# A decoder layer on eight cores: the slot order of the mixer, softmax weights turned on TensorE, output projections moved up, the last norm by halves

## The chip, the cores and the metric

One Trainium2 chip, eight cores, the same program on each; every core takes one of the eight prompt sequences (2048 tokens) and 16 of the 128 sampled tokens. Weights are shared and nothing is exchanged between cores. The metric is the device time in microseconds (us) of the slowest core. A run's own time lies a little above that core's span from first to last instruction.

## What is computed

One hybrid decoder layer, post-norm with residual scaling: a SwiGLU half step, two mixers in parallel behind gates, a second SwiGLU half step, each followed by a layer norm.

```python
hp = layer_norm(ALPHA * hp + 0.5 * swiglu(hp, ffn1_w_up[l], ffn1_w_down[l]), ln1_g[l], ln1_b[l])
mp, kp, vp, sp = prompt_mixers(hp, w_in[l], attn_sinks[l], rel_bias, ...)
hp = layer_norm(ALPHA * hp + mp, ln2_g[l], ln2_b[l])
hp = layer_norm(ALPHA * hp + 0.5 * swiglu(hp, ffn2_w_up[l], ffn2_w_down[l]), ln3_g[l], ln3_b[l])
...
p = jnp.exp(s - m); p = p / (p.sum(-1, keepdims=True) + jnp.exp(sink - m))
o = jnp.einsum('bnhgqs,bnshd->bnqhgd', p.astype(v.dtype), v)
...
scores = jnp.einsum('bnihd,bnjhd->bnhij', q, k) * dmask
inner = jnp.einsum('bnhij,bnjhe->bnihe', scores, v)
s_final, s_prev = lax.scan(step, s0, u)
merged = jax.nn.sigmoid(ga) * (o_attn @ w_attn_out) + jax.nn.sigmoid(gb) * (r @ w_ret_out)
```

The first mixer is sliding-window attention (window 128, eight heads, two key heads, a sink and a bias per head) in blocks of 128 queries; the second is retention with rotary q and k, in chunks of 128, with a state carried from chunk to chunk. The sampled tokens go through the same layer with a cache and a state given.

## The kernel before, in words

The program is written by hand, engine by engine: `pe_prog`, `act_prog`, `dve_prog`, `pool_prog` and `sp_prog` each list one engine's instructions in order, and named semaphores are the only ties between them (`e.wait_ge(sem("d_E"), s + 1)` waits until DVE has raised `d_E` so often). Nothing reorders the work: an instruction that waits holds everything behind it on its engine.

The 2064 tokens of a core are 17 tiles (16 of 128, one of 16) in five column groups (512, 512, 512, 256, 272). The stages, in order:

- **First half step.** `pe_unit` computes the gate and up halves of one 128-column block j for one group (16 matmuls, 110 units in all), ACT applies silu, DVE multiplies (L1362). Ahead of the fourth unit PE, ACT and DVE set up the bias from small constants that SP loads first (L391 to L397, PE L1081 and L1082). `pe_down` then projects down tile by tile, and DVE norms each tile (`dve_ln`).
- **Sixteen slots**, one for each 128-token block s. In a slot PE computes the attention scores of block s (`pe_scores`, L875, into PSUM banks 0 to 3), some transposed q and k projections for a later group (`pe_ct`, L853, banks 4 and 5), P times V of block s-2 (`pe_PV`, bank 6), then the projections of block s: retention v (`pe_proj_vr`, L927, bank 2), q and k (`pe_proj_qk`, L934, banks 0 and 1), the retention gate (`pe_proj_gr`, L941, bank 3), attention v (`pe_proj_v`, L950). Between them stand the retention matmuls of block s-1: `pe_U` (L885, the state's update), `pe_rs` (L895, scores) and `pe_ro` (L903 and L905, output), and from slot 8 on two `pe_state` (L991) for the sampled tokens. DVE masks the scores out of PSUM (`dve_E`: the masked copy L1404 frees the banks and raises `d_E`; then bias, maximum, sink), scales the exponentials (`dve_P`), rotates q and k (`dve_rot`, L1442 and L1443), masks the retention scores (`dve_scm`, L1422), gates (`dve_sgr`, L1488), adds up the state (`dve_S`, L1432), masks the turned softmax weights (`dve_PT`, L1449 and L1450) and takes the statistics of the head norm. The softmax weights Pb are turned by a DMA transpose into the tile PT (`sp_PT`, L518), the rotated q and k likewise (`sp_qkT`, L508). The first projection behind the scores, L927, waits for `d_E`; the next slot's scores wait for `d_rot`, `a_vr` and `d_sgr`.
- **Gates.** Forty gate blocks (`pe_gate`: four groups of matmuls each); behind those named in `WO_AT` one tile's output projection follows (`pe_wo`, L1043), with its norm on DVE, its cast on ACT and a DMA transpose into hT, 17 tiles in all. `order_gates` lists this order, with the first 16 units of the second half step at its end, and every engine walks that list.
- **Second half step**, as the first. Units 16 on (the first of group 4) wait until all 17 tiles of hT are there.

## Time and profile before

| what | value |
| --- | --- |
| median of 3 runs | 1524.64 us (1524.18 to 1524.67) |
| the profiled execution's own time | 1526.24 us |
| its span, slowest of 8 cores (core 0) | 1524.7 us |
| spans of the cores | 1511.6 to 1524.7 us |
| PE busy | 1410.4 us, 93% of the span |
| DVE, ACT, POOL busy | 46%, 23%, 19% |

A profile row gives an engine, a source line, an operation with its tiles and shape; the busy time is the union of the instructions' durations. The granted clock of TensorE (PEclk) is shown as a share of 2.4 GHz and has two levels, 1.2 and 2.4 GHz; a mean of 0.88 is a mix of both. In a row of idle time the arrow names what came last before the engine could go on.

### The profile page before, as it was taken

Reading aid. Unit: us, or ns where it says so; the run is one execution under the profiler, and the core shown is the slowest. Engines: PE = TensorE matmul, PEld = TensorE weight load, DVE = VectorE, ACT = ScalarE, POOL = GpSimd, SP = SyncE. Lnnn points to the kernel's source line nnn. Section 1 sums busy time; section 2 is a strip of 40 time slices with the busy share of each in tenths; the row PEclk is TensorE's granted clock in tenths of the full one; section 3 lists DMA queues with packets and bytes.
Section 4 is the critical chain, followed back from the end, with each engine's and each line's share of the span. In section 5 each row is a group of like instructions: output and inputs, shape, how many; then the busy total and the mean of one; then the engine's idle time right before and its main releaser. Section 6 shows DMA issues by size and latency. Waiting matters only on the chain.

```text
span 1524.7 us, 21933 instructions; the slowest of 8 cores (1511.6 to 1524.7 us)
## 1 busy us (share of the span) xinstructions
PE 1410.4 (93%) x7759; PEld 738.6 (48%) x7759; DVE 702.4 (46%) x1165; ACT 347.9 (23%) x859; POOL 288.3 (19%) x312
## 2 busy tenths in 40 slices
...
GB/s 153 64 164 63 49 63 83 56 30 116 183 170 184 48 61 62 61 71 69 64 53 163 162 82 98 105 178 65 117 89 110 117 111 139 53 116 99 111 110 56
DMA packets 122763, 150.54 MB, mean 99 GB/s; under 512 B 81912, under 2 KB 85760, under 8 KB 122368
## 3 DMA queue, kind: packets, MB, share of 16 engines
...
q8 instruction: 64, 1.05, 0.3%
q14 instruction: 43, 0.35, 0.1%
...
## 4 chain that ended last, share of the span: by engine, by line
PE 85%; DVE 9%; issue 2%; DMA 2%; ACT 1%; POOL 0%; DVEq 0%; POOLq 0%; ACTq 0%; SPq 0%
PE ps L802 40%; PE ps L821 21%; PE ps L1043 4%; PE ps L934 4%; PE ps L927 3%; PE ps L1007 3%; PE ps L1012 3%; PE ps L1023 2%; PE ps L1028 1%; DVE E L1404 1%; PE ps L991 1%; DMA hT<-xT 1%; DVE PTm L1450 1%; PE ps L941 1%; DVE PTm L1449 1%
## 5 line engine op out<-in xcount | busy, mean ns | idle before, releaser
L802 PE MATMUL ps<-hT,wup 128*128 128x512 bf16 (+2 forms) x3520 | 620.1, 339 | 24.9 <-DMA hT<-xT 17.8
L802 PEld LDWEIGHTS ps<-hT,wup 128*128 128x128 bf16 x3520 | 345.4, 98 | 298.6 <-issue 29.0
L1362 DVE TENSOR_TENSOR actT<-sg,ps 128x512 bf16<-128x512 f32 (+2 forms) x220 | 128.5, 584 | 457.4 <-ACT sg L1153 457.0
L821 PE MATMUL ps<-wdn,actT 128*128 128x512 bf16 (+1 forms) x1496 | 323.8, 379 | 3.8 <-DVE actT L1362 2.5
L821 PEld LDWEIGHTS ps<-wdn,actT 128*128 128x128 bf16 (+1 forms) x1496 | 145.1, 97 | 182.4 <-issue 6.9
L1153 ACT ACTIVATE sg<-ps 128x512 f32<-128x512 f32 (+2 forms) x220 | 113.3, 515 | 507.3 <-PE ps L802 505.9
L600 POOL TENSOR_TENSOR mvt<-mvt,cst 128x1 f32<-128x1 f32 x51 | 59.0, 1157 | 478.2 <-DVE mvt L1380 478.2
L1373 DVE SCALAR_TENSOR_TENSOR xr<-ps,xr 128x1024 f32<-128x1024 f32 (+1 forms) x34 | 41.6, 1224 | 129.5 <-PE ps L821 129.5
L927 PE MATMUL ps<-w1b,hT 128*128 128x512 bf16 x128 | 44.9, 514 | 33.7 <-DVE E L1404 33.7
L718 POOL TENSOR_TENSOR mT<-ma,tb 128x512 bf16<-128x512 f32 (+2 forms) x40 | 51.3, 1284 | 101.2 <-DVE tb L1500 83.9
L934 PE MATMUL ps<-w1b,hT 128*128 128x512 bf16 x256 | 65.0, 412 | 0.0
L1007 PE MATMUL ps<-hT,gw 128*128 128x512 bf16 (+2 forms) x320 | 62.4, 338 | 0.9 <-ACT vtok L1224 0.9
L1012 PE MATMUL ps<-hT,gw 128*128 128x512 bf16 (+2 forms) x320 | 62.4, 338 | 0.6 <-ACT tb L1239 0.6
L1043 PE MATMUL ps<-wo,mT 128*128 128x512 bf16 (+1 forms) x272 | 61.5, 379 | 0.0
L587 POOL DMA_DIRECT2D wup<-f1u x22 | 12.0, 556 | 220.5 <-PE ps L802 219.7
L1391 DVE SCALAR_TENSOR_TENSOR xr<-xr,mvt,lnb 128x1024 f32<-128x1024 f32 (+1 forms) x34 | 43.7, 1284 | 18.3 <-POOL mvt L600 18.3
L645 POOL TENSOR_TENSOR stS<-stS,cst 128x512 f32<-128x512 f32 x16 | 16.6, 1038 | 181.4 <-DMA stS<-st 165.6
L1161 ACT CAST hb<-xr 128x1024 bf16<-128x1024 f32 (+1 forms) x17 | 17.8, 1045 | 142.9 <-DVE xr L1391 107.8
L1188 ACT ACTIVATE E<-E,sm 128x128 f32<-128x128 f32 x128 | 49.6, 395 | 3.1 <-DVE sm L1416 3.0
L1496 DVE SCALAR_TENSOR_TENSOR ma<-ta,ps 128x512 f32<-128x512 f32 (+2 forms) x40 | 23.3, 582 | 52.9 <-PE ps L1023 33.2
L681 POOL TENSOR_TENSOR qk<-rA,rB 128x512 bf16<-128x512 f32 x16 | 20.3, 1270 | 141.0 <-DVE rB L1443 141.0
L1376 DVE BATCH_NORM_STATS2 stt<-xr 128x6 f32<-128x512 f32 (+1 forms) x68 | 43.7, 684 | 3.5
...
## 6 DMA issues: line engine op xcount, KB each, us to landing
...
```

Of the source, the lines that this page charges most:

```text
L600: e.tensor_tensor(out=mvt[:, 3:4], in0=mvt[:, 2:3], in1=cst[:, C_MH:C_MH + 1], op=ALU.pow).then_inc(sem("g_rstd"), 1)
L718: e.tensor_tensor(out=mT[g][:, dt, 0:n], in0=ma[v % 2][:, 0:n], in1=tb[v % 2][:, 0:n], op=ALU.add).then_inc(sem("g_m"), 1)
L802: ins = e.matmul(ps[:, b + half, 0:n], lhsT=wup[(j + 2) % 6][:, kc, half, :], rhs=hT[g][:, kc, :], start=(kc == 0), stop=(kc == 7))
L821: ins = e.matmul(ps[0:n, 2 * (i % 3) + dh, :], lhsT=actT[g][:, j, lc:lc + n], rhs=wdn[:, j, dh * 512:(dh + 1) * 512], start=(j == 0), stop ...
L927: ins = e.matmul(ps[:, 2, :], lhsT=hT[g][:, kc, lc:lc + 128], rhs=w1b[:, kc, 1152:1664], start=(kc == 0), stop=(kc == 7))
L934: ins = e.matmul(ps[:, b, :], lhsT=hT[g][:, kc, lc:lc + 128], rhs=w1b[:, kc, 128 + b * 512:640 + b * 512], start=(kc == 0), stop=(kc == 7))
L1007: ins = e.matmul(ps[:, 0, 0:n], lhsT=gw[dt][:, kc, :], rhs=hT[g][:, kc, :], start=(kc == 0), stop=(kc == 7))
L1012: ins = e.matmul(ps[:, 1, 0:n], lhsT=gw[dt][:, 8 + kc, :], rhs=hT[g][:, kc, :], start=(kc == 0), stop=(kc == 7))
L1043: ins = e.matmul(ps[0:n, 4 + dh, :], lhsT=mT[g][:, kc, lc:lc + n], rhs=wo[:, kc, dh * 512:(dh + 1) * 512], start=(kc == 0), stop=(kc == 7))
L1153: e.activation(out=sg[u % 3][:, 0:n], in_=ps[:, 2 * pair_of(f, u), 0:n], func=AF.Silu).then_inc(sem("a_silu"), 1)
L1188: e.activation(out=E[s % 2][:, h, :], in_=E[s % 2][:, h, :], func=AF.Exp, bias=sm[:, s % 2, 1, h:h + 1], accum_out=sm[:, s % 2, 2, h:h + 1])
L1362: e.tensor_tensor(out=actT[g][:, j, :], in0=sg[u % 3][:, 0:n], in1=ps[:, 2 * pair_of(f, u) + 1, 0:n], op=ALU.mult).then_inc(sem("d_act"), 1)
```

## The change

The order within a slot is changed on PE, DVE, ACT and POOL, the softmax weights are turned by eight TensorE transposes into PSUM bank 5 (`pe_PT`) in place of a DMA transpose, the maximum is taken negated (one small DVE operation fewer), 14 output projections stand among the gates where 13 stood, the constants are loaded behind the first group's input and used after seven units where it was three, and the last tile's norm is done by column halves.

PE in one slot (s = 5), from the end of PV to the first retention output; ps is PSUM, w1b the projection weights, hT the input; before:

```order
L916 MATMUL ps<-PTm_117,vtok_113 64x512
L927 MATMUL ps<-w1b_98,hT_44 128x512 x8
L885 MATMUL ps<-vrb_111,qk_108 128x128 x4
L895 MATMUL ps<-qkT_110 128x128 x4
L934 MATMUL ps<-w1b_98,hT_44 128x512 x16
L941 MATMUL ps<-w1b_98,hT_44 128x512 x8
L903 MATMUL ps<-vrb_111,scm_119 128x128
L905 MATMUL ps<-Sb_129,qkT_110 128x128
```

and now, from the end of PV to the end of the slot:

```order
L928 MATMUL ps<-PTm_118,vtok_114 64x512
L946 MATMUL ps<-w1b_99,hT_44 128x512 x16
L896 MATMUL ps<-qkT_111 128x128 x4
L935 MATMUL ps<-w1b_99,hT_44 128x512 x8
L953 MATMUL ps<-w1b_99,hT_44 128x512 x8
L886 MATMUL ps<-vrb_112,qk_109 128x128 x4
L917 MATMUL ps<-identb_64,Pb_117 128x128 x8
L962 MATMUL ps<-w1b_99,hT_44 128x128 x8
```

The q and k projection (16 matmuls) now comes first behind the wait for the masked copy, the state's update U comes after all three wide projections, the eight transposes of Pb follow it, and the retention output stands behind the scores of the next slot.

DVE in the same slot, from the scaling of the exponentials to the small softmax sums; before:

```order
L1483 TENSOR_TENSOR Pb_116<-E_106,sm_75 128x1024
L1422 TENSOR_TENSOR scm_119<-ps,mg_131 128x512
L1442 TENSOR_TENSOR rA_104<-ps,rot_136 128x1024
L1443 TENSOR_TENSOR rB_105<-ps,rot_136 128x1024
L1488 SCALAR_TENSOR_TENSOR sgr_121<-sgr_121,ps 128x512
L1432 TENSOR_TENSOR Sst_127<-Sg_128,ps 128x512
L1449 TENSOR_TENSOR PTm_117<-PT_118,trib_65 128x1024
L1450 TENSOR_TENSOR PTm_117<-PT_118,trib_65 128x1024
L1455 BN_STATS gst_72<-ps 128x6 x4
```

and now:

```order
L1537 TENSOR_TENSOR Pb_117<-E_107,sm_76 128x1024
L1495 TENSOR_TENSOR rA_105<-ps,rot_136 128x1024
L1496 TENSOR_TENSOR rB_106<-ps,rot_136 128x1024
L1475 TENSOR_TENSOR scm_119<-ps,mg_131 128x512
L1485 TENSOR_TENSOR Sst_127<-Sg_128,ps 128x512
L1542 SCALAR_TENSOR_TENSOR sgr_120<-sgr_120,ps 128x512
L1503 TENSOR_TENSOR PTm_118<-ps,trib_65 128x1024
L1504 TENSOR_TENSOR PTm_118<-ps,trib_65 128x1024
L1509 BN_STATS gst_73<-ps 128x6 x4
```

The rotation moves ahead of the retention mask, the state's sum ahead of the gate, and the two mask operations on the softmax weights read PSUM where they read the tile PT.

PE where the last output projection stands among the units of the second half step (the 16-row one is tile 16; hT_46 is group 3, hT_47 group 4); before:

```order
L802 MATMUL ps<-hT_45,wup_59 128x512 x16
L1043 MATMUL ps<-wo_156,mT_155 16x512 x16
L802 MATMUL ps<-hT_46,wup_56 128x256 x16
L802 MATMUL ps<-hT_46,wup_57 128x256 x16
L802 MATMUL ps<-hT_46,wup_58 128x256 x16
L802 MATMUL ps<-hT_46,wup_59 128x256 x16
L802 MATMUL ps<-hT_47,wup_56 128x272 x16
```

and now:

```order
L1056 MATMUL ps<-wo_156,mT_155 16x512 x16
L801 MATMUL ps<-hT_45,wup_57 128x512 x16
L801 MATMUL ps<-hT_45,wup_58 128x512 x16
L801 MATMUL ps<-hT_45,wup_59 128x512 x16
L801 MATMUL ps<-hT_46,wup_56 128x256 x16
L801 MATMUL ps<-hT_46,wup_57 128x256 x16
L801 MATMUL ps<-hT_46,wup_58 128x256 x16
L801 MATMUL ps<-hT_46,wup_59 128x256 x16
L801 MATMUL ps<-hT_47,wup_56 128x272 x16
```

Three more units of 512 columns lie between the last output projection and the first unit of group 4.

The diff, cut to its core (the renumbered columns of the small softmax tile, the sampled tokens' copies of it and the unchanged context are left out):

```diff
 GEND = [max(i for i, x in enumerate(GORD) if x[0] == g) for g in range(NG)]
-WO_AT = [11, 13, 15, 17, 19, 21, 23, 26, 29, 31, 34, 37, 39]
+WO_AT = [11, 13, 15, 17, 19, 21, 23, 25, 27, 29, 31, 33, 36, 39]
 CT_PRO = [(0, c) for c in range(5)]
...
         def sp_prog(e):
+            e.wait_ge(sem("ld_xT0"), 32)
             e.dma_start(out=cst[:], in_=consts_d).then_inc(sem("ld_set"), 16)
...
                     sp_mixer_first(e)
+                if stage == 2 and i == NT - 1:
+                    for dh in range(2):
+                        e.wait_ge(sem("d_last"), dh + 1)
+                        e.dma_start(out=yp[c0:c0 + n, dh * 512:dh * 512 + 512], in_=xr(stage, i)[:, dh * 512:dh * 512 + 512]
+                                    ).then_inc(sem("st_last"), 16)
+                    continue
                 e.wait_ge(sem("d_h"), ln_no(stage, i) + 1)
...
                 e.tensor_tensor(out=qk[s % 2][:, :, 64:128], in0=rA[:, :, 1, :], in1=rB[:, :, 0, :], op=ALU.add).then_inc(sem("g_rot"), 1)
+                if s >= 1:
+                    pool_Sg(e, s - 1)
...
                     done += 1
-            for u in range(3 * (NT - done) + 4):
+            for u in range(NINT):
                 o.append(("up", u))
...
                                        start=(j == 0), stop=(j == NJ - 1))
+                    if f == 1 and i == NT - 1 and dh == 0:
+                        ins.then_inc(sem("p_last"), 1)
                 ins.then_inc(sem("p_dn"), 1)
...
                     e.wait_ge(sem("a_v"), s)
-                if bank == 5 and s > SMP_SLOT + 2:
-                    e.wait_ge(sem("a_sqT"), 1)
+                if bank == 5 and s >= 2:
+                    e.wait_ge(sem("d_PT"), s - 1)
             for kc in range(8):
...
             ins.then_inc(sem("p_ro"), 1)
+        def pe_PT(e, k):
+            e.wait_ge(sem("d_P"), k + 1)
+            e.wait_ge(sem("a_ct"), ct_until(min(k + 1, 15)))
+            if k == SMP_SLOT + 1:
+                e.wait_ge(sem("a_sqT"), 1)
+            if k == 0:
+                e.wait_ge(sem("t_hT"), 16 * NT)
+            for i in range(8):
+                ins = e.transpose(out=psT16[5][:, i * 128:(i + 1) * 128], in_=Pb[:, i, :], identity=identb[:])
+            ins.then_inc(sem("p_PT"), 1)
         def pe_PV(e, k):
...
+            for kc in range(8):
+                ins = e.matmul(ps[:, 2, :], lhsT=hT[g][:, kc, lc:lc + 128], rhs=w1b[:, kc, 1152:1664], start=(kc == 0), stop=(kc == 7))
+            ins.then_inc(sem("p_vr"), 1)
+        def pe_proj_qk(e, s):
+            g, lc = place(s)
             e.wait_ge(sem("d_E"), s + 1)
...
-            for kc in range(8):
-                ins = e.matmul(ps[:, 2, :], lhsT=hT[g][:, kc, lc:lc + 128], rhs=w1b[:, kc, 1152:1664], start=(kc == 0), stop=(kc == 7))
-            ins.then_inc(sem("p_vr"), 1)
-        def pe_proj_qk(e, s):
-            g, lc = place(s)
...
-            for u in range(3):
+            for u in range(7):
...
+            e.wait_ge(sem("d_act"), 4)
...
-            for u in range(3, NU):
+            for u in range(7, NU):
...
                 pe_scores(e, s)
+                if s >= 2:
+                    pe_ro(e, s - 2)
+                if s == SMP_SLOT + 2:
+                    pe_sampled_qkT(e)
                 for _ in CT_SLOT[s]:
                     pe_ct(e, nct)
                     nct += 1
                 if s >= 2:
                     pe_PV(e, s - 2)
+                pe_proj_qk(e, s)
+                if s >= 1:
+                    pe_rs(e, s - 1)
                 pe_proj_vr(e, s)
+                if s >= ST_SLOT:
+                    pe_state(e, 2 * (s - ST_SLOT))
+                pe_proj_gr(e, s)
                 if s >= 1:
                     pe_U(e, s - 1)
-                    pe_rs(e, s - 1)
-                if s >= ST_SLOT:
-                    pe_state(e, 2 * (s - ST_SLOT))
-                pe_proj_qk(e, s)
+                    pe_PT(e, s - 1)
                 if s >= ST_SLOT:
                     pe_state(e, 2 * (s - ST_SLOT) + 1)
-                pe_proj_gr(e, s)
-                if s >= 1:
-                    pe_ro(e, s - 1)
                 pe_proj_v(e, s)
-                if s == SMP_SLOT + 2:
-                    pe_sampled_qkT(e)
+            pe_ro(e, 14)
             for what, i in order_gates():
                 if what == "gate":
                     pe_gate(e, i)
                     if i == 0:
                         pe_PV(e, 14)
                     if i == 1:
+                        pe_rs(e, 15)
                         pe_U(e, 15)
-                        pe_rs(e, 15)
+                        pe_PT(e, 15)
                     if i == 2:
...
             for h in range(8):
-                if h == 7:
+                if h == 4:
+                    act_vr(e, s)
+                    if s >= 2:
+                        act_Sb(e, s - 1)
                     act_tg(e, s)
...
             e.wait_ge(sem("d_S"), s)
+            if s >= 3:
+                e.wait_ge(sem("p_ro"), s - 1)
             e.copy(out=Sb[s % 2][:], in_=Sst[:]).then_inc(sem("a_Sb"), 1)
...
                     act_on(e, s - 2)
-                act_vr(e, s)
                 act_exp(e, s)
...
-                if s >= 1:
-                    act_Sb(e, s)
...
+        def dve_last(e, own):
...
+            h = xr(2, i)
...
+            for dh in range(2):
+                c = slice(dh * 512, dh * 512 + 512)
+                if dh == 0:
+                    e.wait_ge(sem("p_last"), 1)
+                else:
+                    e.wait_ge(sem("p_dn"), 2 * NT)
+                own.done(e.scalar_tensor_tensor(out=h[:, c], in0=ps[:, 2 * (i % 3) + dh, :], scalar=CS, in1=h[:, c], op0=ALU.mult, op1=ALU.add))
+                own.wait()
+                own.done(e.bn_stats(out=stt[:, dh, :], in_=h[:, c]))
+            own.wait()
+            own.done(e.bn_aggr(out=mvt[:, 0:2], in_=stt[:, :, :].rearrange("p a b -> p (a b)")))
+            own.wait()
+            e.tensor_scalar(out=mvt[:, 2:3], in0=mvt[:, 1:2], scalar1=EPS_EFF, scalar2=None, op0=ALU.add).then_inc(sem("d_var"), 1)
+            own.done(e.scalar_tensor_tensor(out=h[:], in0=h[:], scalar=mvt[:, 0:1], in1=lnw[0][:], op0=ALU.subtract, op1=ALU.mult))
+            own.wait()
+            e.wait_ge(sem("g_rstd"), k + 1)
+            for dh in range(2):
+                c = slice(dh * 512, dh * 512 + 512)
+                e.scalar_tensor_tensor(out=h[:, c], in0=h[:, c], scalar=mvt[:, 3:4], in1=lnw[1][:, c], op0=ALU.mult, op1=ALU.add
+                                       ).then_inc(sem("d_last"), 1)
         def dve_down(e, f, own):
             for i, t in enumerate(DOWN):
+                if f == 1 and i == NT - 1:
+                    dve_last(e, own)
+                    return
                 e.wait_ge(sem("p_dn"), f * NT + i + 1)
...
-            own.done(e.tensor_reduce(out=q[:, 0, :], in_=x[:], axis=AX.X, op=ALU.max))
...
-            own.done(e.tensor_tensor(out=q[:, 0, :], in0=q[:, 0, :], in1=sinkb[:], op=ALU.max))
...
-            e.tensor_tensor(out=q[:, 4, :], in0=sinkb[:], in1=q[:, 0, :], op=ALU.subtract)
-            e.tensor_scalar(out=q[:, 1, :], in0=q[:, 0, :], scalar1=-1.0, scalar2=None, op0=ALU.mult).then_inc(sem("d_max"), 1)
+            own.done(e.tensor_reduce(out=q[:, 0, :], in_=x[:], axis=AX.X, op=ALU.max, negate=True))
...
+            own.done(e.tensor_tensor(out=q[:, 1, :], in0=q[:, 0, :], in1=nsink[:], op=ALU.min))
...
+            e.tensor_tensor(out=q[:, 4, :], in0=sinkb[:], in1=q[:, 1, :], op=ALU.add).then_inc(sem("d_max"), 1)
         def dve_scm(e, k):
             e.wait_ge(sem("p_rs"), k + 1)
             if k == 0:
                 e.wait_ge(sem("ld_mg"), 16)
+            else:
+                e.wait_ge(sem("p_ro"), k)
...
         def dve_PT(e, k):
-            e.wait_ge(sem("t_PT"), 16 * (k + 1))
+            e.wait_ge(sem("p_PT"), k + 1)
             if k:
                 e.wait_ge(sem("p_PV"), k)
-            e.tensor_tensor(out=PTm[:, 0, :, :], in0=PT[:], in1=trib[:, 0, :].unsqueeze(1).to_broadcast([128, 8, 128]), op=ALU.mult)
-            e.tensor_tensor(out=PTm[:, 1, :, :], in0=PT[:], in1=trib[:, 1, :].unsqueeze(1).to_broadcast([128, 8, 128]), op=ALU.mult).then_inc(sem("d_PT"), 1)
+            pt = psT16[5].rearrange("p (h q) -> p h q", q=128)
+            e.tensor_tensor(out=PTm[:, 0, :, :], in0=pt, in1=trib[:, 0, :].unsqueeze(1).to_broadcast([128, 8, 128]), op=ALU.mult)
+            e.tensor_tensor(out=PTm[:, 1, :, :], in0=pt, in1=trib[:, 1, :].unsqueeze(1).to_broadcast([128, 8, 128]), op=ALU.mult).then_inc(sem("d_PT"), 1)
         def dve_stats(e, k, own):
...
+            for u in range(4):
+                dve_unit(e, 0, u)
...
+            e.tensor_scalar(out=nsink[:], in0=sinkb[:], scalar1=-1.0, scalar2=None, op0=ALU.mult)
...
-            for u in range(NU):
+            for u in range(4, NU):
                 dve_unit(e, 0, u)
             dve_down(e, 0, own)
             for s in range(16):
                 if s >= 2:
-                    dve_gn(e, s - 2, own)
+                    dve_stats(e, s - 2, own)
                 if s >= 1:
                     dve_rec(e, s - 1, own)
+                if s >= 2:
+                    dve_gn(e, s - 2, own)
                 dve_E(e, s, own)
                 if s >= 1:
                     dve_P(e, s - 1)
+                dve_rot(e, s)
+                if s >= 1:
                     dve_scm(e, s - 1)
-                dve_rot(e, s)
+                    dve_S(e, s - 1)
                 dve_sgr(e, s)
                 if s >= 1:
-                    dve_S(e, s - 1)
                     dve_PT(e, s - 1)
-                    dve_stats(e, s - 1, own)
                 if s == SMP_SLOT:
                     dve_sampled_rot(e)
                 if s == SMP_SLOT + 2:
                     dve_sampled_dot(e, own)
+            dve_stats(e, 14, own)
+            dve_rec(e, 15, own)
             dve_gn(e, 14, own)
-            dve_rec(e, 15, own)
             dve_P(e, 15)
```

## Rows read from the trace of the kernel before

**Rows 1.** Who waited for whom: us in total, times, longest; the whole run

```profile
DVE rA L1442 <- PE ps L934: 45.9, 16, 5.8
...
PE ps L927 <- DVE E L1404: 33.7, 15, 2.9
...
PE ps L895 <- DMA qkT<-qk: 4.4, 1, 4.4
```

**Rows 2.** Stretches: us, each engine's busy us (count), PEclk; slots 2 to 15, 9, 12

```profile
533.60:793.50 259.90, 199.40 (x1224) 108.31 (x1225) 200.08 (x368) 130.60 (x442) 88.00 (x76) 0.88 0.33 63
662.00:678.70 16.70, 14.36 (x108) 8.95 (x109) 13.87 (x27) 9.84 (x33) 5.77 (x6) 1.00 0.35 78
713.60:734.70 21.10, 15.83 (x84) 8.77 (x85) 13.85 (x27) 8.66 (x30) 5.76 (x6) 0.76 0.26 61
```

**Rows 3.** The chain that ended last (start, us, what) in slot 9

```profile
666.10 1.28 DVE E L1404
...
667.62 1.89 PE ps L927 x8
669.51 0.22 PE ps L885 x4
...
670.15 0.87 PE ps L991 x8
671.02 3.48 PE ps L934 x16
...
679.16 1.17 DVE PTm L1449
680.34 0.60 DVE PTm L1450
...
682.82 1.28 DVE E L1404
```

**Rows 4.** The same chain in slot 12

```profile
719.29 3.57 PE ps L927 x8
...
725.33 5.16 PE ps L934 x16
```

**Rows 5.** The page's costliest groups: busy, mean ns, idle before and its releaser

```profile
L927 PE MATMUL ps<-w1b,hT 128*128 128x512 bf16 x128 | 44.9, 514 | 33.7 <-DVE E L1404 33.7
...
L934 PE MATMUL ps<-w1b,hT 128*128 128x512 bf16 x256 | 65.0, 412 | 0.0
```

**Rows 6.** DVE in order of time (start, us), slots 8 and 9

```profile
657.95 1.23 DVE L1442 TENSOR_TENSOR rA<-ps,rot 128x1024 f32<-128x1024 f32 x1 [2.79 <-PE ps L934]
...
672.63 0.68 DVE L1422 TENSOR_TENSOR scm<-ps,mg 128x512 bf16<-128x512 f32 x1
```

**Rows 7.** PE at the start, in order of time

```profile
17.85 12.59 PE L802 MATMUL ps<-hT,wup 128*128 128x512 bf16 x48 [17.85 <-DMA hT<-xT]
...
32.07 4.26 PE L802 MATMUL ps<-hT,wup 128*128 128x512 bf16 x19 [0.70 <-ACT biasx L1248]
```

**Rows 8.** Loads of hT issued at 4.9 to 5.9 us: issue, time to landing

```profile
L596 POOL DMA_DIRECT2D hT<-xT x3: 580/587/596, 4.9 to 5.9; - x3
...
DMA to landing us min/median/max: 25.0/27.8/30.4
```

**Rows 9.** PE behind the last output projection, in order of time

```profile
1072.05 3.67 PE L802 MATMUL ps<-hT,wup 128*128 128x256 bf16 x32
...
1078.93 1.91 PE L802 MATMUL ps<-hT,wup 128*128 128x256 bf16 x16 [1.05 <-DVE actT L1362]
1085.92 4.46 PE L802 MATMUL ps<-hT,wup 128*128 128x272 bf16 x19 [5.08 <-DMA hT<-hb]
```

**Rows 10.** The chain that ended last, at the end of the run

```profile
1510.55 1.24 DVE xr L1373
...
1511.87 1.30 DVE stt L1376 x2
...
1515.44 1.28 DVE xr L1391
```

More of the change, by code:

```diff
@@ L512, in sp_rT @@
             e.dma_start_transpose(out=rT[:, :, k * 128:(k + 1) * 128], in_=rr[k % 2][:]).then_inc(sem("t_r"), 16)
-        def sp_PT(e, k):
-            e.wait_ge(sem("d_P"), k + 1)
-            if k:
-                e.wait_ge(sem("d_PT"), k)
-            e.dma_start_transpose(out=PT[:], in_=Pb[:].rearrange("p a b -> p (a b)")).then_inc(sem("t_PT"), 16)
         def sp_old_state(e, b):
@@ L931, in pe_proj_qk @@
             g, lc = place(s)
+            e.wait_ge(sem("d_E"), s + 1)
+            e.wait_ge(sem("t_hT"), 16 * (DOWN.index(s) + 1))
+            if s == 0:
+                e.wait_ge(sem("ld_w1b"), 128)
             for b in range(2):
@@ L1241, in act_prog @@
         def act_prog(e):
-            for u in range(3):
+            for u in range(7):
                 act_unit(e, 0, u)
@@ L1248, in act_prog @@
             e.copy(out=biasx[:], in_=ps[:, 7, 0:128]).then_inc(sem("set_done"), 1)
-            for u in range(3, NU):
+            for u in range(7, NU):
                 act_unit(e, 0, u)
@@ L1267, in act_prog @@
                 act_E(e, s)
+                if s == SMP_SLOT + 2:
+                    e.wait_ge(sem("p_sqT"), 1)
+                    e.copy(out=qkT32[:].rearrange("p a b -> p (a b)"), in_=ps[:, 5, 0:256]).then_inc(sem("a_sqT"), 1)
                 for _ in CT_SLOT[s]:
@@ L1273, in act_prog @@
                     act_on(e, s - 2)
-                act_vr(e, s)
                 act_exp(e, s)
                 act_v(e, s)
-                if s >= 1:
-                    act_Sb(e, s)
-                if s == SMP_SLOT + 2:
-                    e.wait_ge(sem("p_sqT"), 1)
-                    e.copy(out=qkT32[:].rearrange("p a b -> p (a b)"), in_=ps[:, 5, 0:256]).then_inc(sem("a_sqT"), 1)
                 if s == 12:
@@ L1299, in act_prog @@
                     if i == 0:
+                        act_Sb(e, 15)
                         act_on(e, 14)
@@ L1474, in dve_rec @@
             e.wait_ge(sem("a_exp"), s + 1)
-            own.done(e.tensor_tensor(out=q[:, 5, :], in0=q[:, 2, :], in1=q[:, 3, :], op=ALU.add))
+            own.done(e.tensor_tensor(out=q[:, 0, :], in0=q[:, 2, :], in1=q[:, 3, :], op=ALU.add))
             own.wait()
-            e.reciprocal(out=q[:, 5, :], in_=q[:, 5, :]).then_inc(sem("d_rec"), 1)
+            e.reciprocal(out=q[:, 0, :], in_=q[:, 0, :]).then_inc(sem("d_rec"), 1)
         def dve_P(e, s):
@@ L1481, in dve_P @@
             if s:
-                e.wait_ge(sem("t_PT"), 16 * s)
-            e.tensor_tensor(out=Pb[:], in0=E[s % 2][:], in1=sm[:, s % 2, 5, :].unsqueeze(2).to_broadcast([128, 8, 128]), op=ALU.mult
+                e.wait_ge(sem("p_PT"), s)
+            e.tensor_tensor(out=Pb[:], in0=E[s % 2][:], in1=sm[:, s % 2, 0, :].unsqueeze(2).to_broadcast([128, 8, 128]), op=ALU.mult
                             ).then_inc(sem("d_P"), 1)
```

27 lines of the change are left out of this document (12 added, 15 removed).

## The prediction

> **What bounds the kernel now.** I read four views in this order: the stretches by stage with their clock, the list of who waited for whom, the chain that ended last, and the rows in order of time where the change cuts in. PE is busy 93% of the span, so only three kinds of time can be won: PE's waits, PE time at the low clock level, and the two ends of the run.
>
> Nearly all of the first two lies in the slots. Slots 2 to 15 take 259.9 us with PE busy 199.4 us at a mean clock of 0.88 [rows 2]: 60.5 us of waiting. The waits name each other: PE stands 33.7 us before the first projection for DVE's masked copy, and DVE stands 45.9 us before the rotation for the q and k projection [rows 1]. That is one loop, and the chain shows it [rows 3]: masked copy (ends 667.38), v projection, U, retention scores, a state, q and k projection, then DVE's rotation, gate, state sum, the two mask operations, statistics, and the next masked copy at 682.82, 16.72 us after 666.10. Neither engine is full: in this slot, at full clock, PE is busy 14.36 us and DVE 13.87 us [rows 2].
>
> The low level comes on top. In slot 12, with a mean clock of 0.76, the same eight v matmuls take 3.57 us for 1.89 and the sixteen of q and k 5.16 us for 3.48, and the slot 21.1 us [rows 2 to 4]. Over all slots these two lines were busy 44.9 and 65.0 us [rows 5]; at the durations of slot 9 they would be 16 x 1.89 = 30.2 and 16 x 3.48 = 55.7. So the low level costs the loop 14.7 + 9.3 = 24 us. Once, the loop also waited 4.4 us for the DMA transpose of q and k [rows 1].
>
> **The slots, part by part.** I count from the end of the masked copy. On DVE, the retention mask starts 5.25 us later (667.38 to 672.63) [rows 3, 6], with bias, maximum and scaling done. Without the negation (about 0.1) the rotation may start at 5.15. The q and k projection now comes first on PE: 0.24 to be seen, 3.48 for it, so 3.7 us. DVE's wait is gone, covered by 1.4 us. The rotation is 2 x 1.23 = 2.45 [rows 6], the retention mask 0.68, the state sum and the gate likewise: 9.6 us.
>
> The two mask operations read PSUM now. Bounds: 0.60 each, as the second does today, and 1.23, as the rotation takes for as many elements out of PSUM [rows 3, 6]; I take 1.23, the row that reads PSUM, so 2.45 and 12.1 us. By the Trainium skill, VectorE: DVE Perf Modes, section on the perf-mode tier table, a two-tensor operation on 16-bit data runs twice as fast from SBUF but at the single rate once an operand is in PSUM; the row at 0.60 bears the first half out, and the sum by the rule is the one taken, against 28 us less over 14 slots if it ran at 0.60 and DVE alone decided. From the end of these operations to the next masked copy it is 682.82 - 680.94 = 1.88 us and the copy 1.28 [rows 3]. DVE's turn is 15.2 us.
>
> On PE the update U now stands behind all three projections: 0.24 + 3.48 + 0.22 (retention scores, as U) + 1.89 + 1.89 + 0.22 = 7.9 us, and with a state of 0.87 between (slots 8 to 15) 8.8 [rows 3]; some 0.2 to be seen. DVE is ready for the state sum at 5.15 + 2.45 + 0.68 = 8.3. So slots 2 to 7 go by DVE, 15.2 us, and slots 8 to 15 wait 0.7 us for U, 15.9 us. Together 6 x 15.2 + 8 x 15.9 = 218.4 us, against 259.9 - 24 - 4.4 = 231.5 before: **12.9 us**, and the **4.4 us**, since q and k are turned a whole slot ahead of their use.
>
> What is queued behind the new waits: ACT now evicts v, copies the state and waits for the gate projection in the middle of its eight exponentials, and the last four come behind. They end near 11.5 us (8.8 + 0.2 + 0.6 for the tanh, four at 0.4, the sums), and DVE asks for them at 13, so this costs nothing up to 1.5 us of lateness. The eight transposes need 0.44 us at 0.22 for four matmuls of that width, twice that at the low level [rows 3]; they fit behind U while DVE does the state sum and the gate. By the Trainium skill, TensorE: Matmul & The Clock Gate, Part 4, a 128x128 transpose took about 275 ns in a kernel; eight in a row at that price, an estimate, would be 2.2 us and delay the mask operations by 0.6 us a slot, 8 us in all. On SP the DMA of PT is gone. POOL's state scaling moves behind the rotation's sums and is needed a slot later. All of that I cost at nothing.
>
> The low level is the unknown. It follows PE's waiting. The new turn has 218.4 - (199.4 - 24 + 14 x 0.44) = 37 us of it before any loss, against 60.5. I let the 24 us shrink in that proportion, to **14.6 us, 9.4 us less**. Ends: 24 (no change) and 0 (slots 9 and 11 of today, with little waiting, have none).
>
> **The other parts.** *Output projections.* PE waits 5.08 us for the last tile of hT at the first unit of group 4 and 1.05 for DVE, which is still in that tile's norm; behind the wait 19 matmuls of 272 columns take 4.46 us where 32 of 256 take 3.67 [rows 9], that is 4.46 - 19 x 0.122 = 2.1 us at the low level. The transpose lands 13.9 us after the last output projection (1072.05 to 1085.92). Now three units of 512 columns lie between (16 matmuls at 0.215 each, 10.3 us) and four of 256 (7.3 us): 17.6 us, so all of it goes, **8.2 us**. The moved projection displaces PE work one for one. Ends: 5 and 9.
>
> *Start.* The constants no longer stand before the first input, so the first unit can begin earlier than 17.85. But the fifth unit needs the second group, whose second piece lands at 5.4 + 27.8 = 33.2 us [rows 8]; today it starts at 32.07 + 16 x 0.216 = 35.5. The gain stops at 2.3 us, and the set-up (30.44 to 32.07) [rows 7], which was ahead of that unit, comes after it: 2.3 - 1.6 = **0.7 us**. Ends: 2.5 to the good, 1.5 to the bad if the wait ahead of the fifth unit costs clock.
>
> *Last norm.* Half of the residual sum and of the statistics now runs under PE's last half: 0.62 + 0.65 = **1.3 us** [rows 10]. Ends 1.0 and 1.9 (a smaller last store).
>
> **Sum.** 12.9 + 4.4 + 9.4 + 8.2 + 0.7 + 1.3 = 36.9 us off the profiled execution's 1526.24, 1489.3. That execution lies 1.6 us above the median of 1524.64, so I expect a median of **1488 us**. About 0.2%, 3 us, is what a measurement of this kernel can tell from no change.
>
> **The rivals.**
> - *The low level stays* at 24 us: 1488 + 9.4 = 1497. For it: in slots 12 to 15 no transposed projection fills PE, and 2 to 3 us of waiting stay before the masked copy. Against: slots 8 to 11 become nearly full.
> - *The low level vanishes*: 1488 - 14.6 = 1473. For it: slot 9 lost nothing with 1.28 us of waiting.
> - *A new wait of about 2 us a slot* (U for the state, the second half of the exponentials behind the gate projection, or eight slow transposes): 14 x 2 = 28 us back, 1516. For it: S, the gate and the next scores now stand one behind the other on what PE does last; against: each has its slack above.
> - *Slower, by the clock*: PE sits at the low level for most of every slot. The loop now has 32 wide matmuls on PE between masked copy and U, where it had 24; each eight cost 3.57 - 1.89 = 1.68 us more there [rows 3, 4], 6.7 us a slot, 94 us over 14 slots. Against it stand the 17.3 us of the clean loop, the 24 us lost today and 10.2 us of the other parts, 51.5 us or 3.7 a slot: it decides from 18 of the 32 matmuls at the low level in every slot. All of them would give 1488 - 14.6 + 94 = 1567. Against: today's loss is 24 / 14 = 1.7 us a slot with more waiting.
> - *The change doesn't do what it says at the hand-over*: the last hT lands late all the same, 8.2 us back, 1496. Against: 17.6 - 13.9 = 3.7 us of slack.
>
> **How the numbers follow.** Forecast, 1480 to 1494: 0.43. The low level stays, or the hand-over fails: 0.24. It vanishes: 0.14. A new wait: 0.11. Slower: 0.08. The range 1469 to 1508 takes in the first three and the smaller new waits, with the bounds of the mask operations and of the ends of the run; it leaves out the slower case, the larger waits and a sliver below. Faster takes the first three cases and most of the new waits, 0.89; same 0.03 and slower 0.08 share the rest.
>
> **What would show it.** Right: L1495 no longer waits for PE; the wait before the first projection behind the scores falls from 33.7 to under 25 us; slots 8 to 11 near 16 us at a clock near 1.0; the mask operations at 1.2 us each; no wait for hT at the first unit of group 4; the first unit near 15 us, with a short wait before the fifth. Wrong: the slots' mean clock still below 0.9 with turns over 17 us; DVE standing before the state sum by more than 1 us, or ACT's last exponentials ending after DVE's statistics.

## The result, and the profile after

The changed kernel takes 1472.09 us (median of 4 runs, 1470.97 to 1474.38) beside 1524.64 us of the kernel before: a ratio of 0.9658, with a 95% interval of 0.9639 to 0.9677. The forecast was 1488 us, the range 1469 to 1508: faster, as forecast, and 16 us better. The profiled execution took 1470.97 us; its span is 1469.4 us on core 7, with a mean granted clock of 0.99 on every core. Runs that a disturbance lengthened (here one of the kernel before, 1785 us) are left out of the medians and ratios here and below.

I set the stages of the two traces beside each other (slowest core each, by the first row of each stage):

| stage | before, us | after, us | won | forecast |
| --- | --- | --- | --- | --- |
| up to the first scores | 507.75 | 507.11 | 0.6 | 0.7 |
| slots 0 and 1 | 25.82 | 24.95 | 0.9 | not counted |
| slots 2 to 15 | 259.94 | 216.48 | 43.5 | 26.7 |
| gates and second half step | 716.52 | 707.75 | 8.8 | 8.2 |
| behind the last matmul | 14.7 | 13.1 | 1.6 | 1.3 |

Everything but the slots came out within 1 us. For the gates and the second half step that is in part luck, as the row is that of the slowest cores: the seven others take 704.5 to 706.5 us, beside 716.1 to 717.4 before, 10 to 13 us less. So the slots are what has to be explained. Stretches of the changed kernel (us, busy time of PE, PEld, DVE, ACT, POOL with counts, granted clock, DMA share, GB/s): slots 2 to 15, then slots 6, 10 and 13.

```profile
532.06:748.54 216.48, 185.43 (x1341) 104.87 (x1341) 182.01 (x356) 132.41 (x447) 84.06 (x75) 0.96 0.33 59
599.39:613.16 13.77, 12.01 (x84) 6.15 (x85) 12.77 (x26) 9.38 (x33) 6.10 (x6) 1.00 0.18 37
656.21:670.79 14.58, 13.74 (x110) 8.63 (x108) 12.77 (x26) 9.61 (x33) 6.22 (x7) 1.00 0.31 71
699.94:716.25 16.31, 13.48 (x94) 7.56 (x93) 12.84 (x26) 8.97 (x33) 6.08 (x6) 0.90 0.26 64
```

Against [rows 2] the clock of these slots has gone from 0.88 to 0.96, and a slot without a loss lasts 13.77 or 14.58 us where the forecast had 15.2 and 15.9. The waits of PE and of DVE in the slots (us, times, longest) answer to [rows 1]:

```profile
PE ps L946 <- DVE E L1455: 17.2, 11, 2.6
PE ps L896 <- DMA qkT<-qk: 7.2, 1, 7.2
...
DVE Sst L1485 <- PE ps L886: 16.0, 14, 5.2
...
DVE rA L1495 <- PE ps L946: 4.6, 4, 1.5
```

DVE's wait before the rotation has gone from 45.9 us to 4.6, PE's wait for the masked copy from 33.7 to 17.2. New is DVE's wait for U, 16.0 us, 5.2 of it in slot 4; and the wait for the DMA transpose of q and k, which was to vanish, has grown from 4.4 to 7.2 us. DVE in order of time in slot 6, from one masked copy to the next, shows the turn:

```profile
602.41 1.31 DVE L1455 COPY_PREDICATED E<-pmask,ps 128x1024 f32<-128x1024 int32 x1
603.75 0.17 DVE L1524 SCALAR_TENSOR_TENSOR gmv<-gmv 128x4 f32<-128x4 f32 x1
...
608.55 1.22 DVE L1495 TENSOR_TENSOR rA<-ps,rot 128x1024 f32<-128x1024 f32 x1
609.68 1.22 DVE L1496 TENSOR_TENSOR rB<-ps,rot 128x1024 f32<-128x1024 f32 x1
610.82 0.68 DVE L1475 TENSOR_TENSOR scm<-ps,mg 128x512 bf16<-128x512 f32 x1
611.73 0.69 DVE L1485 TENSOR_TENSOR Sst<-Sg,ps 128x512 f32<-128x512 f32 x1 [0.23 <-PE ps L886]
612.34 0.68 DVE L1542 SCALAR_TENSOR_TENSOR sgr<-sgr,ps 128x512 f32<-128x512 f32 x1
612.93 0.68 DVE L1503 TENSOR_TENSOR PTm<-ps,trib 128x1024 bf16<-128x1024 bf16 x1
613.53 0.68 DVE L1504 TENSOR_TENSOR PTm<-ps,trib 128x1024 bf16<-128x1024 bf16 x1
614.43 0.89 DVE L1509 BATCH_NORM_STATS2 gst<-ps 128x6 f32<-128x128 f32 x4 [0.22 <-PE ps L906]
...
616.18 1.29 DVE L1455 COPY_PREDICATED E<-pmask,ps 128x1024 f32<-128x1024 int32 x1
```

The reader sees two things. The mask operations (L1503, L1504) take 0.68 us each out of PSUM, not 1.23. And the starts of operations that follow each other lie closer than their durations: 1.13 us for 1.22, 0.60 for 0.68. PE in slot 4 shows the stall, with the two wide projections behind it partly at the low level (3.62 and 2.35 us for 1.89):

```profile
577.59 0.58 PE L896 MATMUL ps<-qkT 128*128 128x128 bf16 x4 [7.22 <-DMA qkT<-qk]
577.97 3.62 PE L935 MATMUL ps<-w1b,hT 128*128 128x512 bf16 x8
581.39 2.35 PE L953 MATMUL ps<-w1b,hT 128*128 128x512 bf16 x8
```

The start and the hand-over, PE in order of time, answer to [rows 7, 9]: the first unit at 15.10, a short wait before the fifth (1.87 us; the row names DVE's product, in the trace of core 0 it is the load of the second group, 1.99 us), and behind the last output projection no wait at all where 5.08 us stood.

```profile
15.10 15.94 PE L801 MATMUL ps<-hT,wup 128*128 128x512 bf16 x64 [15.10 <-DMA hT<-xT]
32.91 10.52 PE L801 MATMUL ps<-hT,wup 128*128 128x512 bf16 x48 [1.87 <-DVE actT L1383]
...
1013.37 3.62 PE L1056 MATMUL ps<-wo,mT 128*16 128x512 bf16 x16
1016.92 48.28 PE L801 MATMUL ps<-hT,wup 128*128 128x512 bf16 x299
```

### The profile page after: what moved, and what is told of

Same layout as the page of the kernel before. It is cut to its first block, busy times and chain, and to the rows that moved or that the text cites. A ratio compares the mean times of both kernels' runs of the same rounds, so it can differ in the third digit from the quotient of the medians.

```text
span 1469.4 us, 22199 instructions; the slowest of 8 cores (1462.0 to 1469.4 us)
## 1 busy us (share of the span) xinstructions
PE 1395.8 (95%) x7887; PEld 735.4 (50%) x7887; DVE 680.1 (46%) x1152; ACT 349.6 (24%) x859; POOL 284.7 (19%) x312
## 4 chain that ended last, share of the span: by engine, by line
PE 89%; DVE 4%; DMA 3%; issue 2%; ACT 1%; POOL 0%; DVEq 0%; POOLq 0%; ACTq 0%; SPq 0%
PE ps L801 42%; PE ps L820 22%; PE ps L946 4%; PE ps L1056 3%; PE ps L1020 3%; PE ps L1025 3%; PE ps L935 2%; PE ps L953 2%; PE ps L1041 2%; PE ps L1036 2%; DMA hT<-hb 1%; PE ps L854 1%; DMA qkT<-qk 1%; DVE E L1455 1%; PE ps L1004 1%
## 5 line engine op out<-in xcount | busy, mean ns | idle before, releaser
L801 PE MATMUL ps<-hT,wup 128*128 128x512 bf16 (+2 forms) x3520 | 617.5, 338 | 18.8 <-DMA hT<-xT 15.1
L946 PE MATMUL ps<-w1b,hT 128*128 128x512 bf16 x256 | 61.2, 395 | 17.2 <-DVE E L1455 17.2
L946 PEld LDWEIGHTS ps<-w1b,hT 128*128 128x128 bf16 x256 | 24.7, 100 | 53.0 <-issue 28.3
L1412 DVE SCALAR_TENSOR_TENSOR xr<-xr,mvt,lnb 128x1024 f32<-128x1024 f32 (+1 forms) x33 | 42.4, 1284 | 17.1 <-POOL mvt L599 16.9
L1020 PEld LDWEIGHTS ps<-hT,gw 128*128 128x128 bf16 x320 | 31.0, 98 | 25.5 <-issue 1.0
```

Source lines behind the costliest of these rows:

```text
L801: ins = e.matmul(ps[:, b + half, 0:n], lhsT=wup[(j + 2) % 6][:, kc, half, :], rhs=hT[g][:, kc, :], start=(kc == 0), stop=(kc == 7))
L946: ins = e.matmul(ps[:, b, :], lhsT=hT[g][:, kc, lc:lc + 128], rhs=w1b[:, kc, 128 + b * 512:640 + b * 512], start=(kc == 0), stop=(kc == 7))
L1020: ins = e.matmul(ps[:, 0, 0:n], lhsT=gw[dt][:, kc, :], rhs=hT[g][:, kc, :], start=(kc == 0), stop=(kc == 7))
```

## The experiments

Times are medians; the ratio is to the kernel before on the same chip. The chips differ little: the median of the kernel before lies between 1524.3 and 1525.6 us on all that were used. The turn of a slot is the distance between two starts of its scores (the rows of L876 in the changed kernel):

| kernel | us | ratio, 95% | slot 4 | slots 5 to 7 | slots 9 to 11 |
| --- | --- | --- | --- | --- | --- |
| changed | 1472.1 | 0.9658 (0.9639 to 0.9677) | 24.0 | 13.8 | 14.6 |
| changed, again | 1472.4 | 0.9660 (0.9639 to 0.9680) | 24.3 | 13.8 | 14.6 |
| weights turned by DMA | 1475.6 | 0.9646 (0.9536 to 0.9755) | 14.9 | 14.4 to 16.8 | 15.1 |
| POOL's scaling earlier | 1468.8 | 0.9594 (0.9526 to 0.9662) | 19.0 | 14.2 | 14.6 |
| v projection first | 1477.5 | 0.9698 (0.9674 to 0.9721) | 17.1 | 14.6 | 14.6 to 15.1 |
| a third mask operation | 1485.4 | 0.9756 (0.9723 to 0.9788) | 21.6 | 14.6 to 16.3 | 15.4 |
| loads behind the sums | 1470.0 | 0.9650 (0.9622 to 0.9678) | 14.3 | 13.8, slot 5 20.7 | 14.6 |
| loads behind the sums, useless work | 1470.3 | 0.9653 (0.9591 to 0.9715) | 14.3 | 13.8, slot 5 19.3 | 14.6 |
| two buffers for qkT | 1462.4 | 0.9594 (0.9574 to 0.9614) | 14.7 | 13.8 | 14.6 |
| two buffers, scaling earlier | 1466.8 | 0.9626 (0.9605 to 0.9647) | 17.3 | 14.2 | 14.6 |
| loads behind POOL's product | 1461.8 | 0.9589 (0.9573 to 0.9605) | 14.3 | 13.8 | 14.6 |

**The output projections alone**, in the kernel before.

```diff
-WO_AT = [11, 13, 15, 17, 19, 21, 23, 26, 29, 31, 34, 37, 39]
+WO_AT = [11, 13, 15, 17, 19, 21, 23, 25, 27, 29, 31, 33, 36, 39]
...
-            for u in range(3 * (NT - done) + 4):
+            for u in range(NINT):
```

> The kernel before with one part of the change alone: the new places of the output projections and the three units of 512 columns behind them. My theory: PE's wait for the last tile of hT (5.08 us), the 1.05 us for the norm and the 2.1 us at the low clock level go, 8.2 us, so about 1516 us; the trace shows no wait for hT at the first unit of group 4. Rival: the time won there in the changed kernel came from elsewhere, or the wait moves to the next unit, and this stays at 1524 to 1525.

1512.6 us, ratio 0.9927 (0.9895 to 0.9959): 6 to 16 us won, with the 8.2 of the theory inside. On core 4 PE runs through behind the last output projection:

```profile
1041.01 3.62 PE L1043 MATMUL ps<-wo,mT 128*16 128x512 bf16 x16
1044.79 80.42 PE L802 MATMUL ps<-hT,wup 128*128 128x512 bf16 x489 [0.16 <-issue]
```

The term stands, but it is not all: on cores 4 to 7 the gates and the second half step take 704.3 to 705.9 us, where they took 716.1 to 717.0, so 10 to 13 us less. Gone too are waits of PE among the gates, 0.62, 0.90 and 0.74 us on core 0 before, which the forecast had not counted.

**Useless work where PE waited**, in the kernel before: the same output, six matmuls more in slots 3 to 15.

```diff
+                if s >= 3:
+                    pe_filler(e, s, 6)
                 pe_proj_vr(e, s)
```

> The kernel before with six useless matmuls of 512 columns (about 1.3 us) ahead of the v projection in slots 3 to 15, where PE stands 33.7 us in all for the masked copy. Theory: the low clock level comes from PE's standing, so useless work there takes away over half of the 24 us that it costs: 1505 to 1515 us, a mean clock of the slots above 0.93. Rival: the level follows something else (a stretch of the program, a limit on the sum of the work); then the clock stays at 0.88 and the time at 1524 to 1530.

1507.61 us (1505.79 to 1511.13), ratio 0.9847 (0.9777 to 0.9918). Work for nothing made the kernel 12 to 34 us faster by the interval. Slots 2 to 15 took 240 us for 259.9 on the slowest cores, at 0.95 for 0.88 [rows 2] (the row begins 0.9 us ahead of slot 2), and 234 to 240 for 249 to 260 over all cores:

```profile
532.06:773.00 240.94, 198.23 (x1280) 106.89 (x1304) 201.20 (x370) 132.34 (x446) 88.80 (x76) 0.95 0.34 68
```

Slots 9 and 11, which had no loss before, keep their 16.7 us (16.7 to 16.8); slots 12 to 14, which took 17.9 to 21.1 us on all eight cores, take 16.7 to 17.3. So the low level is what PE's standing costs, and not a property of these slots.

**The weights turned by DMA again**, in the changed kernel.

```diff
-                    pe_PT(e, s - 1)
...
-            pt = psT16[5].rearrange("p (h q) -> p h q", q=128)
+            pt = PT[:]
```

> The changed kernel with the softmax weights turned by DMA as before. Theory: the two mask operations then read SBUF and run beside POOL's work, at about 1.1 to 1.2 us each for the 0.68 us out of PSUM, and stand in the loop: 0.8 to 1.0 us a slot, 1483 to 1487 us in all. Rival one: this part brings nothing (the transfer was hidden and DVE has slack), 1471 to 1474. Rival two: the operations keep 0.68 us and the time comes from the wait for the transfer alone.

1475.59 us, less than forecast; the slots say why. The mask operations read SBUF again and take 1.27 and 0.96 us in the mean (rows by line: count, then busy us and mean ns):

```profile
L1512 DVE TENSOR_TENSOR PTm<-PT,trib 128x1024 bf16<-128x1024 bf16 x15 | 19.1, 1273 | 0.2 <-DMA PT<-Pb 0.2
...
L1513 DVE TENSOR_TENSOR PTm<-PT,trib 128x1024 bf16<-128x1024 bf16 x15 | 14.4, 960 | 0.0
```

A slot is 0.5 to 0.65 us longer (slots 6 and 9 to 11), and slots 5 and 7 lose clock as well, but the stall of slot 4 is not there (14.9 us for 24.0). Without that accident this part would, by this sum, be worth some 4 + 9 = 13 us, the size that the theory gave, hidden in the total. Why the transpose was in time here is told with slot 4 below.

**POOL's scaling of the state at its old place**, in the changed kernel.

```diff
                     pool_gn(e, s - 2)
+                    pool_Sg(e, s - 2)
...
-                if s >= 1:
-                    pool_Sg(e, s - 1)
```

> The changed kernel with POOL's scaling of the state at its old place, ahead of the rotation's sums. Theory: it then runs beside DVE's work behind the masked copy and slows it: the small operation of the norm goes from 0.17 back to 0.70 us, 0.5 us a slot on the path to the rotation, about 7 us: 1478 to 1480. Rival: I costed the move at nothing, and it is nothing: 1471 to 1474.

1468.76 us: faster, so the sum of the theory fell. Its mechanism did not: in DVE's order of time the small operation stands until POOL's scaling has ended at 616.49, 0.93 us for 0.17.

```profile
615.58 0.93 DVE L1524 SCALAR_TENSOR_TENSOR gmv<-gmv 128x4 f32<-128x4 f32 x1
```

and POOL beside it:

```profile
615.45 1.04 POOL L692 TENSOR_TENSOR Sg<-Sst,cst 128x512 f32<-128x512 f32 x1
```

Slots 5 to 7 are 0.45 us longer; slots 9 to 11 are not, as DVE's wait for U takes it up. What it won is slot 4: 19.0 us for 24.0 on the slowest cores, 15.0 to 15.3 on the seven others, where the changed kernel has 20.0 to 24.7. On the slowest core slots 2, 5 to 7 and 12 take that back, though (slots 2 to 14 last 198.4 us for 198.8), and its span is shorter by its gates and second half step, 704.7 us for 707.7; so this run alone does not show what the old place is worth; the pair with two buffers, below, says more.

**The v projection first**, in the changed kernel.

```diff
-                pe_proj_qk(e, s)
+                pe_proj_vr(e, s)
...
-                pe_proj_vr(e, s)
+                pe_proj_qk(e, s)
```

> The changed kernel with the v projection ahead of that of q and k, as before. Theory: q and k then end 0.24 + 1.73 + 3.61 = 5.6 us behind the masked copy, DVE is ready at 4.84, so it waits 0.8 us a slot and the loop is that much longer: 14 x 0.8 = 11 us, 1480 to 1486 us. Rival: DVE's wait for U (16.0 us in the changed kernel) takes it up, since U's end doesn't move with the order of the two: 1471 to 1475.

1477.45 us, between theory and rival. DVE stands 32.3 us before the rotation for 4.6, but no longer before the state sum at all; so slots 5 to 7 lose 0.9 us and slots 9 to 11 at most 0.5. Here too the stall hides a part: slot 4 is 6.9 us shorter (17.1 for 24.0), and without that the order is worth some 12 us, the theory's size, though a part of it is lost clock (slots 3, 12 and 14 at 0.89 to 0.90 for 1.00) and not the wait that the theory names.

```profile
DVE rA L1495 <- PE ps L946: 32.3, 16, 4.7
```

**A third mask operation**, in the changed kernel.

```diff
+            e.tensor_tensor(out=Pb[:], in0=pt, in1=cst[:, 0:128].unsqueeze(1).to_broadcast([128, 8, 128]), op=ALU.mult)
             e.tensor_tensor(out=PTm[:, 0, :, :], in0=pt, in1=trib[:, 0, :]...
```

> The changed kernel with a third mask operation, whose product nobody reads and whose second factor is fp32; it should take about 1.2 us, the sum by which I took the two mask operations too long (2 x 1.23 for 2 x 0.68, 1.1 us). Theory: these operations stand in the loop in every slot, as I reckoned: 14 x 1.2 = 17 us more, 1487 to 1490 us. Rival: the loop no longer goes through them (PE's chain decides), and less than half of it shows: 1472 to 1480.

1485.43 us: 13 us more, and 16 if slot 4 is left out, which is 2.4 us shorter here: the theory, and not the rival. Slots 5, 6 and 9 to 11 are 0.8 us longer, DVE's 0.22 us before the statistics covers some of the 1.13, and more slots lose clock. The rows by line also price what I had mis-sized: out of the same PSUM tile the product with an fp32 factor takes 1.22 us (L1503 here; the row shows the type of the first factor alone), with a bf16 factor 0.68.

```profile
L1503 DVE TENSOR_TENSOR Pb<-ps,cst 128x1024 bf16<-128x1024 bf16 x14 | 17.0, 1217 | 0.0
...
L1504 DVE TENSOR_TENSOR PTm<-ps,trib 128x1024 bf16<-128x1024 bf16 x14 | 9.5, 679 | 0.0
```

**The stall in slot 4.** First the gate weights' loads behind the sums, alone and with useless work in slots 12 to 15.

```diff
-                if s in (2, 4):
-                    pool_gw(e, s // 2 - 1)
...
                 e.tensor_tensor(out=qk[s % 2][:, :, 64:128], ...).then_inc(sem("g_rot"), 1)
+                if s in (2, 4):
+                    pool_gw(e, s // 2 - 1)
```

> The changed kernel with POOL's two loads of the gate weights (slots 2 and 4) issued behind the rotation's sums and not at the slot's head. Theory: the DMA transpose of q and k in slot 4 no longer runs beside the load, its wait of 7.2 us and the low clock behind it (some 2 us) go: 1462 to 1465 us. Rival: the transposes are late in any case, as they are still issued in the slot of their use, or the load meets another transfer: 1470 to 1474.

> The kernel with the later loads and eight useless matmuls of 512 columns (1.7 us) ahead of the projection of q and k in slots 12 to 15, where PE stands some 2 us for the masked copy. Theory: this keeps the clock in slots 13 and 15, where the projection took 5.30 us for 3.61: 2 to 3.4 us less than without them, 1459 to 1462. Rival: the useless work delays the projection by as much as it saves: 1463 to 1467.

1469.96 and 1470.33 us. The first went by its rival: slot 4 takes 14.3 us and slot 5 now 20.7, as the load meets the next transpose. The second keeps the clock: slots 12 to 14 take 14.6 us on all eight cores, where without it each core has one to three of them at 16 us and more. But on three cores PE then stands 3.3 to 6.5 us among the gates, its runs scatter from 1466.85 to 1475.76, and the two medians agree; whether it gains stays open.

Then two buffers for the transposed q and k, the same with POOL's scaling early, and the changed kernel as it is for a measure.

```diff
-        qkT = Z.alloc("qkT", [128, 8, 128], BF16)
+        qkT = [Z.alloc("qkT%d" % i, [128, 8, 128], BF16) for i in range(2)]
...
-                e.wait_ge(sem("p_ro"), k)
+                e.wait_ge(sem("p_rs"), k)
+            if k >= 2:
+                e.wait_ge(sem("p_ro"), k - 1)
```

> The changed kernel unaltered, on the chip of the next two, as their measure: every theory expects the 1471 to 1474 us seen before.

> The changed kernel with two buffers for the transposed q and k in the space that the DMA transpose of the softmax weights gave up, so that each DMA transpose is issued in the slot before its use, as I had taken it to be. Theory: the wait of 7.2 us in slot 4 goes, with some 2 us at the low clock level behind it: 1462 to 1466 us, and no wait for qkT in the trace. Rival one: the loop's slack already lay behind this wait (later loads of the gate weights took off 2 us only): 1469 to 1472. Rival two: the transposes now meet other DMA work in the middle of the slot and are late elsewhere: no gain.

> The same with POOL's scaling of the state back ahead of the rotation's sums. Theory: the loop runs from the masked copy through PE's projections to U, so the 0.7 us that this adds on DVE ahead of the state sum are hidden by its wait for U, and this equals the kernel with two buffers within 2 us. Rival: the 3 us by which this place beat the changed kernel are its own (POOL's sums come earlier, or the clock is better), and it comes out 2 to 4 us below the kernel with two buffers.

1472.36, 1462.39 and 1466.75 us. With two buffers the wait is down to 0.2 us. But the transposes are not issued a slot ahead even so: POOL's second sum ends only at the head of the next slot, and the issue in slot 6 comes 1.0 us behind the scores where it was 1.25. With the scaling early it is 4 us slower: 0.45 us in slots 5 to 7 each, and 2.6 us in slot 4, where the load was now issued 0.24 us ahead of the transpose. I had expected less than 2.

Last, one buffer, and the loads behind POOL's product for the retention output.

```diff
                     pool_r(e, s - 2)
+                if s in (2, 4):
+                    pool_gw(e, s // 2 - 1)
```

> The changed kernel with one buffer for qkT and the two loads of the gate weights issued behind POOL's product for the retention output, some 8 us into slots 2 and 4, when the DMA transpose of the slot's head has landed and the next is 6 us off. Theory: the wait in slot 4 comes only from a load of 0.79 MB being in flight while the transpose is, so it goes: 1461 to 1466 us, as with two buffers, whose transposes were issued only 0.3 to 0.8 us earlier in the slot. Rival: it was the second buffer that took the wait away, and the load, which took 10 to 14 us, now holds up the transpose at the head of slot 5: 1468 to 1473.

1461.83 us, ratio 0.9589 (0.9573 to 0.9605): with the two buffers the best of all, some 10 us below the changed kernel by one moved statement. Slot 4 takes 14.3 us on all eight cores, where the changed kernel has 20.0 to 24.7. The landing of the transposes between 540 and 600 us, from issue, here (minimum, median, maximum):

```profile
DMA to landing us min/median/max: 3.1/3.7/4.6
```

and in the changed kernel:

```profile
DMA to landing us min/median/max: 3.1/4.3/14.5
```

In the traces of slot 4 (slot 5 where said) the landing goes with the order of the two issues, and the wait follows it (us: load behind transpose, transpose from issue to landing, PE's longest wait for that transpose):

| kernel | load behind transpose | landing | wait |
| --- | --- | --- | --- |
| changed, twice | 0.15, 0.16 | 14.5, 15.8 | 7.2, 8.5 |
| a third mask operation | 0.13 | 11.6 | 4.1 |
| v first | 0.53 | 7.3 | 1.7 |
| by DMA; two buffers | 0.60; 0.77 | 7.6; 8.0 | none; 0.2 |
| loads behind POOL's product | 7.5 | 3.1 | none |
| before; scaling early; two buffers, scaling early | -0.18; -0.47; -0.24 | 10.1; 10.1; 10.3 | 4.4; 2.9; 2.8 |
| loads behind the sums, slot 5 | -0.70 | 11.1 | 4.3 |

With a lead of 0.5 to 0.8 us the transpose still lands some 4 us late, but PE waits 1.7 us at most. Where the load is issued after the landing, it takes 3.1 us.

## Why the prediction was right and wrong

By its own steps, with the clean turn of a slot from the table above (6 x 13.76 + 8 x 14.58 = 199.2 us for slots 2 to 15):

- **The loop's mechanism was right.** DVE's wait for q and k went, slots 5 to 7 go by DVE, slots 9 to 12 by U, which comes 0.8 us later there (0.7 forecast). DVE stands 1.03 us before the state sum in slots 10 to 12, so a sign that the prediction had named for being wrong (more than 1 us there) came true, just: DVE was ready sooner than it had reckoned. The order of the projections alone is worth 5 us in the total, some 12 beside the shorter stall.
- **The failed step is the size of the two mask operations**, "I take 1.23, the row that reads PSUM": they take 0.68 us, 0.60 from start to start. The row at 1.23 had fp32 operands; what I carried over as the price of PSUM was that of fp32. The third operation shows both prices on one tile. From the start of the first to the end of the second that is 1.28 us for the 2.45 of the forecast, most of the 1.44 us by which the clean turn is shorter. Beside this the rotation starts 4.83 us behind the end of the masked copy, not 5.15, and takes 2.27 us by its starts, not 2.45, as I had added durations; two waits of 0.2 us take some back. The forecast's "28 us less" for operations at 0.60 was reckoned wrong: 14 x 2 x 0.63 is 17.6. By the Trainium skill, VectorE: DVE Perf Modes, section on the perf-mode tier table, any PSUM operand sets a two-tensor operation to the single rate; the measured 0.68 us contradicts it, and the measurement decides. By the Trainium skill, VectorE: DVE Perf Modes, section Why PSUM operands drop a tier, a PSUM operand leaves 16-bit data the doubled rate and holds fp32 to the single one: with that the trace agrees, at 0.68 and 1.22 us.
- **"4.4 us, since q and k are turned a whole slot ahead of their use" was wrong.** The issue still waits for POOL's sums and for the retention output, at the slot's head; the wait is 7.2 us, 2.8 more. Nor was being issued late the cause of the wait: with the issue at the same place and the load moved there is none. The load beside it is the cause. In the kernel before the load stood 0.18 us ahead of that transpose, which landed after 10.1 us; that its 4.4 us came from the load too is likely, but no run moved the load there.
- **The low level**: 9.4 us off was too little. With the same projection at 3.61 us by its durations the loss was 14.7 + 65.0 - 16 x 3.61 = 21.9 us before (not 24: I had mixed the chain's 3.48 with busy time). Now L946 is busy 61.2 us, 3.4 too many, and slot 4 adds 2.2: 5.6 left, 16.3 won. The cause (it follows PE's waiting) is shown by the useless work; the proportion I used is not a law.
- **POOL's scaling**, which the prediction moves and costs at nothing, is worth 0.45 us in each slot that DVE decides. By the Trainium skill, SBUF — State Buffer, section SBUF: two separate sides, a DVE operation with two SBUF inputs and a GpSimd operation that reads SBUF block each other for a whole instruction; the trace agrees, as the 0.17 us operation took 0.93 until POOL had ended, and the mask operations 1.27 and 0.96 us from SBUF and 0.68 from PSUM.
- **The transposes on PE** cost what I took: eight in 0.45 us from start to start (611.32 to 611.77 in slot 6). By the Trainium skill, TensorE: Matmul & The Clock Gate, Part 4, a 128x128 transpose took about 275 ns in one kernel; eight of them took far less than eight times that here.
- **The other parts**: 8.2, 0.7 and 1.3 us came out as 8.8, 0.6 and 1.6 on the slowest cores.

The sum for slots 2 to 15: forecast were 218.4 us of clean turns and 14.6 of the low level, 233.0 (its text has 12.9 us won where its own numbers give 13.1). Measured are 199.2 of clean turns, 5.6 of the low level in these projections, 7.2 of the transpose and 4.4 more in slots 2, 3, 4 and 15 (1.8 of it in slot 2, at a clock of 0.89; the rest is not taken apart), 216.4. So the forecast was 19.2 and 9.0 us too high in two terms and 7.2 and 4.4 too low in two others, and that it missed by only 16 us, 3 us inside its range, is in part luck. The time fell on the rival "the low level vanishes", 1473, but not for its reason: the level did not vanish, and had the mask operations taken 1.23, the third operation says, the time would be near 1485.
